# Fox attention: the largest scores over the partitions by GpSimd's partition_all_reduce instead of TensorE's transposes

## The chip, the core and the metric

The kernel runs on one core of a Trainium2 chip, as one launch. The metric is the device time of one execution in microseconds (us); lower is better. A core has TensorE (PE in the profile; its weight loads are the row PEld), VectorE (DVE), ScalarE (ACT), GpSimd (POOL), and SyncE (SP), whose queue issues the DMAs of this kernel. Each engine works through its own list of instructions in order; semaphores hold one engine back until another has come to a point.

## The reference, cut to what matters

The whole is two blocks of a transformer on 1024 tokens of width 1024, all in float32. The second layer of the first block is "Fox": softmax attention of 16 heads of 64 channels, whose scores carry the sums of forget gates.

```python
def fox_layer(x, g_in, w_in, b_f, w_out):
    z = rms_norm(x, g_in) @ w_in
    q, k, v, f_logit, gate = split_cols(z, ODD_SPLITS)
    log_cum = jnp.cumsum(jax.nn.log_sigmoid(f_logit + b_f), axis=1)
    o = causal_block_attention(q, k, v, log_cum=log_cum)    # by heads
    return x + (o * jax.nn.silu(gate)) @ w_out

def causal_block_attention(q, k, v, log_cum):    # for a block of queries
    s = jnp.einsum('bqhd,bkhd->bhqk', qi, k) * scale
    s = s + ci[..., :, None] - lc_t[..., None, :]
    s = jnp.where(mask, s, -jnp.inf)
    p = jax.nn.softmax(s, axis=-1)    # over the keys
    return jnp.einsum('bhqk,bkhd->bqhd', p, v)
```

The softmax subtracts the largest score of each query before the exponential. Here the scores stand turned: keys on the partitions, queries along the free dimension. So "the largest of a query" is a maximum over 128 partitions.

## The kernel before

The attention goes in 16 units. Unit u takes one pair of heads p = u // 2 and one half of the queries g = u % 2 (512 of 1024). A unit with even u has 4 blocks of 128 keys, one with odd u has 8, for each of two heads h. Beside the attention TensorE computes the projections that the following pairs of heads need, in "quads": products of 512x512x512 done as seven matrix products j = 0 to 6 each (a Strassen scheme), four matmuls to a product. The quad of unit u makes what a later unit works on.

How a unit runs:

- TensorE writes the scores of a block into one of four ring banks. VectorE (line 2059, `empty`) or, for blocks wholly below the diagonal, ScalarE (line 2008) adds the gate's term and writes them into SBUF, `sx(g, h, b, lo)`.
- VectorE (`largest`, line 2075) keeps the larger of each block and what it has, so that `MR[h]` holds 128 partitions x 512 queries. The last one signals `kmax_done`.
- TensorE (`pe_fox_turn_largest`) turns `MR[h]` in four 128x128 pieces into bank 4 + h. VectorE (line 2165) reduces each to one negated maximum per query, in `MX`. TensorE (`pe_fox_spread_largest`) turns these columns, broadcast to 128 columns, back into bank 4 + h, where every partition then holds the negated maximum of each query. These transposes are recorded at line 175, in a group of eight for each step and unit. Quads 2 and 3 stand between the two.
- VectorE (`dve_fox_move`, line 2107) adds bank 4 + h to the scores in SBUF, ScalarE (line 2016) takes the exponential in place, GpSimd (lines 2201 and 2205) sums the blocks into `SU[h]`.
- In the next unit's turn TensorE multiplies the exponentials with V (`pe_fox_values(u - 1)`) and sums `SU` over the partitions (`pe_fox_sums`), and VectorE divides (lines 2115 to 2126).

What sets the order is written out by hand, a list for each engine:

- TensorE: scores of u with quad 0 or 1 in between; in odd units the turning of V (also line 175, eight transposes); values and sums of u - 1; turn the largest; quads 2 and 3; spread the largest; quads 4, 5 and 6; in odd units quad 0 of u + 1.
- VectorE: `dve_fox_largest(u)`; quad 1; gates in odd units (line 1871); division of u - 1; the two reductions; quads 2 and 3; additions for h = 0; quad 4 (lines 1832 and 1833); additions for h = 1; quads 5 (line 1835) and 6 (line 1838). A quad's product stays in one of two banks, 6 and 7, until VectorE has taken it, and TensorE waits for that.
- ScalarE: scores of u (line 2008); quad 0's copy (line 1809); the copies of the turned V in odd units; exponentials of both heads; in even units the tanh of the gates (line 1815).
- GpSimd: the left factors of quad u + 1 (`pool_left`, lines 1847 to 1852), then the sums of unit u. Before `pool_left` it waits for weights, which SP's queue loads when an earlier quad is done.

Scores, exponentials and V of a unit lie in two sets of buffers, by u % 2. Unit 15 has no quad; its place is taken by matmuls of the output projection.

Of the kernel before, what the change touches and what calls it, by code (L numbers as in the profile page):

```python
# [100 lines left out]
def program(nc, x, xt, positions, e_g_in, e_w_in, e_g_q_a, e_w_q_up, e_g_kv_a, e_w_kv_up, e_sinks, e_w_out,  # L101
# [5 lines left out]
    with ctx:  # L107
# [66 lines left out]
        def tr(o, a):  # L174
            return pe.transpose(o, a, ident)  # L175
# [1403 lines left out]
        LEFT = [[tiled(e, 4) for e in s3] for s3 in LEFT]  # L1579
        RIGHT = [tiled(WR[3][:, 0:2048], 4), tiled(WR[3][:, 2048:4096], 4), tiled(A[:, X0:X0 + 2048], 4)]  # L1580
        MR = [scr(40 + 2 * h, 512) for h in range(2)]
        SU = [scr(44 + 2 * h, 512) for h in range(2)]
        RC, MKT = scr(48, 512), scr(50, 512)
        GX = [scr(52 + 2 * n, 512) for n in range(2)]
        LC, NLC = scr(24, 1024), scr(28, 1024)
        NLK = tiled(XB[2][:, 0:128], 8)
        ONEF = XB[2][:, 128:192]
        MX = XB[2][:, 192:200]
        bfc = stats(1)
        d_wf, d_bf = d_xt[3].again(), d_xt[4].again()  # L1590
        wf_zero = event("gate_weights_zeroed")
# [4 lines left out]
        last_sums, tanh_done = p_turned.again(), pt_a.again()  # L1596
        quad_made, quad_a, quad_v = lat_proj.again(7 * 15), lat_sq.again(15), lat_eps.again(7 * 15)
        left_made, right_made = lat_root.again(15), lat_normed.again(4)
        kmax_done, kmax_turned, m_known, m_spread = (e.again() for e in (sw_max, sw_turned, sw_added, ws_done))
        st_moved, st_exp, st_sum, st_pv, st_out = (e.again() for e in (pt_v, sw_exp, sw_out, pv_done, og_done))  # L1600
        vt_turned, vt_a = q_turned.again(), qt_a.again()
        gates_done = sw_gr.again()
# [308 lines left out]
                    m = tr(bank(4 + half)[:, 128 * j:128 * j + 128], VT[:, 128 * t:128 * t + 128])  # L1911
                m.then_inc(vt_turned.sem, 1)

        def pe_fox_turn_largest(u):

            for h in range(2):
                P.wait_ge(kmax_done, 2 * u + h + 1)
                if u:
                    P.wait_ge(st_moved, fox_chunks_before(u - 1, h) + len(fox_chunks(u - 1)))
                else:  # L1920
                    P.wait_ge(lc_out, 1)
                P.wait_ge(vt_a, 2 * ((u + 1) // 2) - 1 + h)
                for j in range(4):
                    m = tr(bank(4 + h)[:, 128 * j:128 * j + 128], MR[h][:, 128 * j:128 * j + 128])
                m.then_inc(kmax_turned.sem, 1)

        def pe_fox_spread_largest(u):

            for h in range(2):
                P.wait_ge(m_known, 2 * u + h + 1)  # L1930
                for j in range(4):
                    m = tr(bank(4 + h)[:, 128 * j:128 * j + 128], MX[:, 4 * h + j:4 * h + j + 1].to_broadcast([128, 128]))
                m.then_inc(m_spread.sem, 1)

        def pe_fox():
            meet(P, out1_over)
            pe_shares(1, bank(7), WF, 1)
            pe_forget(0)
            pe_forget(1)
            for w, n in (("k", 0), ("q", 1), ("k", 1)):  # L1940
                pe_fox_unit((w, 0, n))
            P.wait_ge(decay_done, 2)
            for b in range(8):
                m = pe.transpose(bank(5)[:, 16 * b:16 * b + 16], LC[0:16, 128 * b:128 * b + 128], ident[0:16, 0:16])
            m.then_inc(lc_turned.sem, 1)
            for u in range(FOX_STEPS):
                blocks, quad = fox_blocks(u), u < QUADS
                for c in range(len(blocks) // 4):
                    pe_fox_scores(u, blocks[4 * c:4 * c + 4])
                    if quad and u == 0:  # L1950
                        pe_quad(u, c)
                    elif quad and u % 2 == 0:
                        pe_quad(u, 1, c, 2)
                    elif quad and c < 3:
                        pe_quad(u, c // 2, c % 2, 2)
                if u % 2:
                    pe_fox_turn_values(u // 2)
                    if quad:
                        pe_quad(u, 1, 1, 2)
                if u:  # L1960
                    pe_fox_values(u - 1)
                    pe_fox_sums(u - 1, fox_free(("d", u - 1)))
                pe_fox_turn_largest(u)
                if quad:
                    pe_quad(u, 2)
                    pe_quad(u, 3)
                else:
                    pe_fox_out_ahead(1, 1)
                pe_fox_spread_largest(u)
                if quad:  # L1970
                    for j in range(4, 7):
                        pe_quad(u, j)
                    if u % 2:
                        pe_quad(u + 1, 0)
                else:
                    pe_fox_out_ahead(0, 1)
                    pe_fox_out_ahead(0, 0)
            P.wait_ge(quad_v, 7 * QUADS)
            pe_fox_values(15)
            pe_fox_out_ahead(1, 0, range(0, 4))  # L1980
            pe_fox_sums(15, bank(7))
            pe_fox_out_ahead(1, 0, range(4, NK))
# [28 lines left out]
        def act_fox_exp(u, h):  # L2011
            g = u % 2
            for i, (b, n, lo) in enumerate(fox_chunks(u)):
                C.wait_ge(st_moved, fox_chunks_before(u, h) + i + 1)
                w = sx(g, h, b, lo, n)
                act.activation(w, w, ACT.Exp).then_inc(st_exp.sem, 1)  # L2016

        def act_fox():
            meet(C, out1_over)
            act_shares(1, FS[1], bank(7))  # L2020
            C.wait_ge(ff_biased, 3)
            cs(act.activation(NLC[0:16, :], NLC[0:16, :], ACT.Exp, scale=-1.0))
            cs.done()
            act.activation(NLC[0:16, :], NLC[0:16, :], ACT.Ln, bias=1.0).then_inc(ff_exp.sem, 1)
            for w, n in (("q", 0), ("k", 0), ("q", 1), ("k", 1)):
                act_fox_unit((w, 0, n))
            C.wait_ge(lc_out, 1)
            for u in range(FOX_STEPS):
                act_fox_scores(u, fox_blocks(u))
                if u < QUADS and (u % 2 or u == 0):  # L2030
                    act_quad_first(u)
                if u % 2:
                    C.wait_ge(vt_turned, u)
                    C.wait_ge(st_pv, u - 1)
                    act.activation(VF[:, 0:4, :], tiled(bank(4), 4), ACT.Copy).then_inc(vt_a.sem, 1)
                    C.wait_ge(vt_turned, u + 1)
                    act.activation(VF[:, 4:8, :], tiled(bank(5), 4), ACT.Copy).then_inc(vt_a.sem, 1)
                act_fox_exp(u, 0)
                act_fox_exp(u, 1)
                if u % 2 and u < QUADS:  # L2040
                    act_quad_first(u + 1)
                if u % 2 == 0:
                    act_gate_tanh(u // 2)
            C.wait_ge(gates_done, 16)
            act_out_squares(out2, 0, None)
# [82 lines left out]
        def dve_fox():  # L2128
# [23 lines left out]
            for u in range(FOX_STEPS):  # L2152
                dve_fox_largest(u)
                if u < QUADS and u % 2 == 0:
                    dve_quad(u, 1)
                if u % 2:
                    if u < QUADS:
                        dve_quad(u, 1)
                    for n in range(2):
                        dve_fox_gate(u // 2, n)  # L2160
                if u:
                    dve_fox_out(u - 1)
                for h in range(2):
                    V.wait_ge(kmax_turned, 2 * u + h + 1)
                    vec.tensor_reduce(MX[:, 4 * h:4 * h + 4], tiled(bank(4 + h), 4), AXX, MAX,
                                      negate=True).then_inc(m_known.sem, 1)
                if u < QUADS:
                    dve_quad(u, 2)
                    dve_quad(u, 3)
                dve_fox_move(u, 0)  # L2170
                if u < QUADS:
                    dve_quad(u, 4)
                dve_fox_move(u, 1)
                if u < QUADS:
                    dve_quad(u, 5)
                    dve_quad(u, 6)
# [7 lines left out]
        def pool_fox():  # L2184
# [3 lines left out]
            for u in range(FOX_STEPS):  # L2188
                g = u % 2
                if u + 1 < QUADS:  # L2190
                    pool_left(u + 1)
                for h in range(2):
                    for i, (b, n, lo) in enumerate(fox_chunks(u)):
                        G.wait_ge(st_exp, fox_chunks_before(u, h) + i + 1)
                        if i == 0 and u:
                            fox_made(G, ("d", u - 1))
                        for c in range(b, b + n):
                            s, su = sx(g, h, c, lo)[:, 0, :], SU[h][:, lo:512]
                            if c == 0:
                                if g == 0:  # L2200
                                    gs(pool.tensor_copy(su, s))
                                continue
                            if c > 1 or g == 0:
                                gs.done()
                            m = pool.tensor_tensor(su, sx(g, h, 0, 0)[:, 0, :] if g and c == 1 else su, s, ADD)  # L2205
                            if c < 4 * g + 3:
                                gs(m)
                            else:
                                m.then_inc(st_sum.sem, 1)
# [2023 lines left out]
```

## Time and profile before

| what | us |
|---|---|
| median of 3 runs | 2378.22 |
| lowest and highest of them | 2377.42 and 2380.63 |
| profiled execution, span from first to last instruction | 2377.0 |
| of it, Fox attention | about 650 to 1205 |
| TensorE busy over the span | 2293.3 |

The profile gives no time for the profiled execution beside its span, which lies 1.2 us under the median of the timed runs. Times in the timeline count from the start of the span. A group in a timeline is a run of like instructions: its start, the time from the first's start to the last's end, and in brackets how long the engine idled before it and for whom. In the chain of waits, each piece is what the end of the kernel waited for at that time.

### The profile page before, as it was taken

What the parts mean: (1) busy time and instruction counts of PE and PEld (TensorE: products, weight loads), DVE (VectorE), ACT (ScalarE), POOL (GpSimd) and SP (SyncE); (2) the same over time, 40 slices, a digit from 0 to 9 for tenths busy, and PEclk for the clock granted to TensorE, in tenths of its full rate; (3) what the DMA queues carried; (4) which work ended last, traced back from release to release, by engine and by line L of the source; (5) the groups of instructions that cost most, each with busy time, mean ns of one, the idle gap of its engine ahead of it and who ended that gap; (6) DMA issues with size and microseconds to landing.
All of it is one profiled execution on the core that took longest, in us unless ns stands there. A gap on an engine that the chain in (4) does not pass through costs nothing.

```text
span 2377.0 us, 26007 instructions
## 1 busy us (share of the span) xinstructions
PE 2293.3 (96%) x9753; PEld 1335.1 (56%) x9753; DVE 1268.5 (53%) x2617; ACT 580.5 (24%) x1341; POOL 654.2 (28%) x533
## 2 busy tenths in 40 slices
PE   8899999999999999999999999999999999969996
PEld 4676657664444444444444566774464464457884
DVE  4544424454477787776764546667541144652217
ACT  2344433331122222212121211112110031111115
POOL 1000000025435445345346000001752105512215
PEclk9999999999999999999999999999999999979998
DMA  7000210032011101011025310111343012287976
GB/s 239 1 1 1 89 36 1 1 108 98 24 29 36 31 23 36 18 36 36 18 89 168 111 36 14 45 36 40 129 170 123 0 71 99 99 294 233 313 241 264
DMA packets 134973, 204.38 MB, mean 86 GB/s; under 512 B 17480, under 2 KB 75720, under 8 KB 134840
## 3 DMA queue, kind: packets, MB, share of 16 engines
q1 hardware_dynamic: 127208, 183.61, 23.1%
q0 software_dynamic: 6768, 18.80, 2.9%
q8 instruction: 80, 1.31, 0.2%
q14 instruction: 53, 0.43, 0.1%
q10 hardware_dynamic: 864, 0.22, 0.0%
HBM read 172.26 MB, written 36.19 MB: 88 GB/s over the span
## 4 chain that ended last, share of the span: by engine, by line
PE 88%; DVE 4%; POOL 3%; DMA 2%; issue 2%; ACT 1%; SPq 0%; POOLq 0%; ACTq 0%; DVEq 0%
PE banks L172 82%; PE banks L175 6%; DMA arena<-x_scratch 1%; POOL arena L1474 1%; POOL arena L1492 0%; DVE arena L931 0%; POOL arena L1469 0%; POOL arena L260 0%; POOL arena L1475 0%; POOL out_dram L3679 0%; POOL arena L1477 0%; DMA x_scratch<-arena,slots 0%; DVE arena L2075 0%; DVE arena L470 0%; DMA out_dram<-arena 0%
## 5 line engine op out<-in xcount | busy, mean ns | idle before, releaser
L172 PE MATMUL banks<-arena 128*128 128x512 f32 (+13 forms) x8203 | 2148.2, 451 | 39.2 <-DVE arena L483 10.5
L172 PEld LDWEIGHTS banks<-arena 128*128 128x128 f32 (+4 forms) x8203 | 1174.4, 182 | 919.3 <-issue 829.4
L175 PE MATMUL banks<-arena 128*128 128x128 f32 (+2 forms) x1456 | 206.2, 277 | 23.4 <-DMA arena<-x_scratch,slots 6.4
L175 PEld LDWEIGHTS banks<-arena 128*128 128x128 f32 (+2 forms) x1456 | 166.4, 140 | 89.2 <-issue 65.7
L260 POOL TENSOR_TENSOR arena<-arena 128x1 f32<-128x1 f32 (+1 forms) x93 | 78.4, 843 | 454.9 <-DVE arena L2741 311.8
L2205 POOL TENSOR_TENSOR arena<-arena 128x512 f32<-128x512 f32 (+3 forms) x160 | 154.4, 967 | 166.0 <-ACT arena L2016 146.4
L1469 POOL TENSOR_TENSOR arena<-arena 128x512 f32<-128x512 f32 x4 | 9.3, 2320 | 574.6 <-PE banks L175 455.1
L2016 ACT ACTIVATE arena<-arena 128x512 f32<-128x512 f32 (+4 forms) x160 | 81.6, 576 | 314.4 <-DVE arena L2107 313.3
L2075 DVE TENSOR_TENSOR arena<-arena 128x512 f32<-128x512 f32 (+3 forms) x160 | 105.1, 714 | 28.4 <-ACT arena L2008 28.3
L2107 DVE TENSOR_TENSOR arena<-arena,banks 128x512 f32<-128x512 f32 (+4 forms) x160 | 89.6, 625 | 1.1 <-PE banks L175 1.1
L2059 DVE SCALAR_TENSOR_TENSOR arena<-banks,arena 128x512 f32<-128x512 f32 (+3 forms) x128 | 61.4, 540 | 36.5 <-PE banks L172 36.5
L931 DVE TENSOR_REDUCE arena<-banks 128x1 f32<-128x128 f32 (+7 forms) x64 | 48.1, 756 | 39.2 <-PE banks L172 38.7
L916 ACT ACTIVATE arena<-banks,arena 128x128 f32<-128x128 f32 (+7 forms) x64 | 47.3, 740 | 77.7 <-DVE arena L931 50.3
L2115 DVE RECIPROCAL arena<-banks 128x512 f32<-128x512 f32 x15 | 50.2, 3348 | 11.0 <-PE banks L172 11.0
L1139 DVE SCALAR_TENSOR_TENSOR arena<-arena,banks 128x256 f32<-128x256 f32 (+1 forms) x64 | 22.8, 398 | 57.5 <-PE banks L172 57.5
L1217 ACT ACTIVATE arena<-banks 128x512 f32<-128x512 f32 x32 | 19.0, 595 | 135.9 <-PE banks L175 135.7
L3582 POOL DMA_INDIRECT arena<-x_scratch,slots x21 | 21.9, 1041 | 103.2 <-PE banks L175 90.8
L2773 DVE SCALAR_TENSOR_TENSOR arena<-banks,arena 128x128 f32<-128x128 f32 x32 | 9.2, 288 | 68.2 <-ACT arena L2695 68.1
L1106 ACT ACTIVATE arena<-arena 128x256 f32<-128x256 f32 (+1 forms) x64 | 31.1, 487 | 55.9 <-DVE arena L1148 55.9
L794 DVE SCALAR_TENSOR_TENSOR arena<-arena,banks 128x128 f32<-128x128 f32 x64 | 18.3, 285 | 46.5 <-ACT arena L790 46.5
L776 DVE COPY arena<-banks 128x128 f32<-128x128 f32 (+3 forms) x48 | 23.3, 486 | 35.8 <-PE banks L175 35.8
L1232 ACT ACTIVATE arena<-arena 128x1024 f32<-128x1024 f32 x16 | 16.9, 1057 | 103.2 <-DVE arena L1428 43.2
(348 smaller groups left out, 1769.2 us busy)
## 6 DMA issues: line engine op xcount, KB each, us to landing
arena<-in_w_gate_up_dram SPq DMA_DIRECT2D x17, 2048.0 KB, 10.9
x_scratch<-arena SPq DMA_DIRECT2D x40, 512.0 KB, 2.9
arena<-in_w_down_dram SPq DMA_DIRECT2D x17, 1024.0 KB, 12.2
arena<-in_o_w_in_dram SPq DMA_DIRECT2D x32, 512.0 KB, 5.4
arena<-x_scratch SPq DMA_DIRECT2D x32, 512.0 KB, 6.1
arena<-in_x_dram SPq DMA_DIRECT2D x16, 512.0 KB, 7.1
arena<-in_w_in_dram SPq DMA_DIRECT2D x16, 512.0 KB, 7.2
arena<-in_w_xkv_dram SPq DMA_DIRECT2D x4, 2048.0 KB, 11.7
```

Source lines behind the costliest of these rows:

```text
L172: return pe.matmul(o, a, b, start=start, stop=stop)
L175: return pe.transpose(o, a, ident)
L260: return pool.tensor_tensor(y, v, mhalf[:, 0:v.shape[1]], ALU.pow)
L916: act.activation(mla.weights(s, h)[:, 0:n], bank(2 * h, 2)[:, 0:n], ACT.Exp, bias=a8[:, h:h + 1], accum_out=a8[:, 2 + h:3 + h]).then_inc(e ...
L931: vec.tensor_reduce(a8[:, h:h + 1], bank(2 * h, 2)[:, 0:n], AXX, MAX, negate=True).then_inc(mx_done.sem, 1)
L1106: act.activation(sw3[:, h, lo:256], sw3[:, h, lo:256], ACT.Exp, bias=a8[:, h:h + 1], accum_out=a8[:, 4 + h:5 + h])
L2016: act.activation(w, w, ACT.Exp).then_inc(st_exp.sem, 1)
L2059: vec.scalar_tensor_tensor(sx(g, h, b, lo)[:, 0, :], fox_bank(key)[:, lo:512], NLK[:, b, 2 * p + h:2 * p + h + 1], MKT[:, 0:512 - lo], ADD ...
L2075: m = vec.tensor_tensor(mr, sx(g, h, 0, 0)[:, 0, :] if g and b == 1 else mr, s, MAX)
L2107: vec.tensor_tensor(w, w, tiled(bank(4 + h)[:, lo:512], 1).to_broadcast([128, n, 512 - lo]), ADD).then_inc(st_moved.sem, 1)
L2115: vec.reciprocal(RC, fox_bank(("d", u))).then_inc(ring_v.sem, 1)
L2205: m = pool.tensor_tensor(su, sx(g, h, 0, 0)[:, 0, :] if g and c == 1 else su, s, ADD)
```

## The change

For each unit and head GpSimd runs one `partition_all_reduce` with the maximum from `MR[h]` into `ML[h]`, so that every partition holds the largest score of each query. ScalarE copies it, times -1, into bank 4 + h, from where VectorE adds it as before. The two steps of TensorE, the reductions of VectorE and `MX` go. On GpSimd the calls stand behind `pool_left(u + 1)` and ahead of the sums of u; on ScalarE the copies stand ahead of the exponentials of u. The wait for the bank to be free moves from TensorE to ScalarE. Quads 2 to 6 now follow each other on TensorE.

```diff
         MR = [scr(40 + 2 * h, 512) for h in range(2)]
+        ML = [scr(58, 512), XB[2][:, 512:1024]]
...
-        MX = XB[2][:, 192:200]
...
-        def pe_fox_turn_largest(u):
-
-            for h in range(2):
-                P.wait_ge(kmax_done, 2 * u + h + 1)
...
-                for j in range(4):
-                    m = tr(bank(4 + h)[:, 128 * j:128 * j + 128], MR[h][:, 128 * j:128 * j + 128])
-                m.then_inc(kmax_turned.sem, 1)
-
-        def pe_fox_spread_largest(u):
-
-            for h in range(2):
-                P.wait_ge(m_known, 2 * u + h + 1)
-                for j in range(4):
-                    m = tr(bank(4 + h)[:, 128 * j:128 * j + 128], MX[:, 4 * h + j:4 * h + j + 1].to_broadcast([128, 128]))
-                m.then_inc(m_spread.sem, 1)
...
-                pe_fox_turn_largest(u)
                 if quad:
-                    pe_quad(u, 2)
-                    pe_quad(u, 3)
-                else:
-                    pe_fox_out_ahead(1, 1)
-                pe_fox_spread_largest(u)
-                if quad:
-                    for j in range(4, 7):
+                    for j in range(2, 7):
                         pe_quad(u, j)
                     if u % 2:
                         pe_quad(u + 1, 0)
                 else:
+                    pe_fox_out_ahead(1, 1)
                     pe_fox_out_ahead(0, 1)
                     pe_fox_out_ahead(0, 0)
...
+        def act_fox_spread(u, h):
+
+            C.wait_ge(m_known, 2 * u + h + 1)
+            if u:
+                C.wait_ge(st_moved, fox_chunks_before(u - 1, h) + len(fox_chunks(u - 1)))
+            else:
+                C.wait_ge(lc_out, 1)
+            C.wait_ge(vt_a, 2 * ((u + 1) // 2) - 1 + h)
+            act.activation(bank(4 + h), ML[h], ACT.Copy, scale=-1.0).then_inc(m_spread.sem, 1)
...
+                for h in range(2):
+                    act_fox_spread(u, h)
                 act_fox_exp(u, 0)
                 act_fox_exp(u, 1)
...
-                for h in range(2):
-                    V.wait_ge(kmax_turned, 2 * u + h + 1)
-                    vec.tensor_reduce(MX[:, 4 * h:4 * h + 4], tiled(bank(4 + h), 4), AXX, MAX,
-                                      negate=True).then_inc(m_known.sem, 1)
                 if u < QUADS:
                     dve_quad(u, 2)
                     dve_quad(u, 3)
...
                 if u + 1 < QUADS:
                     pool_left(u + 1)
+                for h in range(2):
+                    G.wait_ge(kmax_done, 2 * u + h + 1)
+                    if u:
+                        G.wait_ge(m_spread, 2 * u + h - 1)
+                    pool.partition_all_reduce(ML[h], MR[h], 128, bass.bass_isa.ReduceOp.max).then_inc(m_known.sem, 1)
                 for h in range(2):
                     for i, (b, n, lo) in enumerate(fox_chunks(u)):
```

## Rows read from the trace of the kernel before

**Rows 1.** The page: busy time of TensorE; clock in 40 slices; last chain by engine.

```profile
PE 2293.3 (96%) x9753; PEld 1335.1 (56%) x9753; DVE 1268.5 (53%) x2617; ACT 580.5 (24%) x1341; POOL 654.2 (28%) x533
...
PEclk9999999999999999999999999999999999979998
...
PE 88%; DVE 4%; POOL 3%; DMA 2%; issue 2%; ACT 1%; SPq 0%; POOLq 0%; ACTq 0%; DVEq 0%
```

**Rows 2.** Busy time by stretches: stretch, length, then each engine, clock, DMA share, GB/s.

```profile
650.00:1205.00 555.00, 551.16 (x1950) 249.00 (x1948) 411.39 (x644) 140.94 (x261) 230.34 (x219) 1.00 0.13 37
854.00:927.00 73.00, 73.00 (x262) 33.03 (x261) 55.69 (x86) 18.36 (x34) 31.60 (x30) 1.00 0.11 29
```

**Rows 3.** Chain of waits in order of time, one pair of units: start, length, what.

```profile
808.66 1.03 PE banks L175 x8
...
816.56 0.87 PE banks L175 x8
...
839.87 1.03 PE banks L175 x8
...
845.78 1.02 PE banks L175 x8
846.80 6.87 PE banks L172 x16
853.67 0.87 PE banks L175 x8
...
881.26 1.03 PE banks L175 x8
```

**Rows 4.** Timeline of VectorE (start, length, line, operation, count, idle before), units 5 to 7.

```profile
841.82 3.29 DVE L2075 TENSOR_TENSOR arena<-arena 128x512 f32<-128x512 f32 x8
...
874.30 5.31 DVE L2075 TENSOR_TENSOR arena<-arena 128x384 f32<-128x384 f32 x6
...
894.71 1.67 DVE L2107 TENSOR_TENSOR arena<-arena,banks 128x512 f32<-128x512 f32 x4
...
900.37 0.69 DVE L1838 TENSOR_TENSOR arena<-arena,banks 128x512 f32<-128x512 f32 x1 [2.74 <-PE banks L172]
...
914.42 3.29 DVE L2075 TENSOR_TENSOR arena<-arena 128x512 f32<-128x512 f32 x8
```

**Rows 5.** Timeline of ScalarE, unit 6 into unit 7.

```profile
868.32 0.60 ACT L1809 ACTIVATE arena<-banks 128x512 f32<-128x512 f32 x1 [4.08 <-PE banks L172]
...
901.09 1.15 ACT L1815 ACTIVATE arena<-arena 128x512 f32<-128x512 f32 x2 [4.12 <-DVE arena L1838]
902.15 2.40 ACT L2008 ACTIVATE arena<-banks,arena 128x512 f32<-128x512 f32 x4
```

**Rows 6.** Groups by line on GpSimd, whole kernel: count, busy, mean ns, idle before.

```profile
L1475 POOL TENSOR_TENSOR arena<-arena 128x512 f32<-128x512 f32 x15 | 19.0, 1264 | 0.0
...
L2201 POOL COPY arena<-arena 128x512 f32<-128x512 f32 x16 | 9.7, 609 | 116.6 <-ACT arena L2016 116.6
```

**Rows 7.** Timeline of GpSimd, units 5 and 6, and unit 15 at the end.

```profile
856.69 16.09 POOL L2205 TENSOR_TENSOR arena<-arena 128x512 f32<-128x512 f32 x14 [17.25 <-ACT arena L2016]
872.75 1.45 POOL L1847 TENSOR_TENSOR arena<-arena 128x512 f32<-128x512 f32 x1
...
877.60 1.33 POOL L1852 TENSOR_TENSOR arena<-arena 128x512 f32<-128x512 f32 x1
...
1215.87 19.83 POOL L2205 TENSOR_TENSOR arena<-arena 128x512 f32<-128x512 f32 x14 [26.14 <-ACT arena L2016]
```

**Rows 8.** Timeline of VectorE in unit 15: the last maxima, the last reciprocal.

```profile
1203.36 1.83 DVE L2075 TENSOR_TENSOR arena<-arena 128x384 f32<-128x384 f32 x5
...
1238.04 3.36 DVE L2119 RECIPROCAL arena<-banks 128x512 f32<-128x512 f32 x1 [0.44 <-PE banks L172]
```

**Rows 9.** TensorE late in the kernel: clock by stretches, and its timeline there.

```profile
2086.00:2094.00 8.00, 6.17 (x46) 0.87 1.01 381
2094.00:2102.00 8.00, 0.76 (x9) 0.50 1.00 331
...
2098.36 0.76 PE L172 MATMUL banks<-arena 128*128 128x128 bf16 x9 [5.06 <-DVE arena L3427]
```

More of the change, by code:

```diff
@@ L1598, in program @@
         left_made, right_made = lat_root.again(15), lat_normed.again(4)
-        kmax_done, kmax_turned, m_known, m_spread = (e.again() for e in (sw_max, sw_turned, sw_added, ws_done))
+        kmax_done, m_known, m_spread = (e.again() for e in (sw_max, sw_added, ws_done))
         st_moved, st_exp, st_sum, st_pv, st_out = (e.again() for e in (pt_v, sw_exp, sw_out, pv_done, og_done))
@@ L1912, in pe_fox_turn_values @@
                 m.then_inc(vt_turned.sem, 1)
-        def pe_fox_turn_largest(u):
-            for h in range(2):
-                P.wait_ge(kmax_done, 2 * u + h + 1)
-                if u:
-                    P.wait_ge(st_moved, fox_chunks_before(u - 1, h) + len(fox_chunks(u - 1)))
-                else:
-                    P.wait_ge(lc_out, 1)
-                P.wait_ge(vt_a, 2 * ((u + 1) // 2) - 1 + h)
-                for j in range(4):
-                    m = tr(bank(4 + h)[:, 128 * j:128 * j + 128], MR[h][:, 128 * j:128 * j + 128])
-                m.then_inc(kmax_turned.sem, 1)
-        def pe_fox_spread_largest(u):
-            for h in range(2):
-                P.wait_ge(m_known, 2 * u + h + 1)
-                for j in range(4):
-                    m = tr(bank(4 + h)[:, 128 * j:128 * j + 128], MX[:, 4 * h + j:4 * h + j + 1].to_broadcast([128, 128]))
-                m.then_inc(m_spread.sem, 1)
         def pe_fox():
@@ L1962, in pe_fox @@
                     pe_fox_sums(u - 1, fox_free(("d", u - 1)))
-                pe_fox_turn_largest(u)
                 if quad:
-                    pe_quad(u, 2)
-                    pe_quad(u, 3)
-                else:
-                    pe_fox_out_ahead(1, 1)
-                pe_fox_spread_largest(u)
-                if quad:
-                    for j in range(4, 7):
+                    for j in range(2, 7):
                         pe_quad(u, j)
```

## The prediction

> **What bounds the kernel now.** I read the page first. TensorE is busy 96% of the span, and 88% of the chain that ended last is its work [rows 1]. Then the busy time by stretches: the Fox attention runs from about 650 to 1205 us, and in it TensorE is busy 551 of 555 us; in a stretch of 73 us in its middle it is busy all of it at a granted clock of 1.00, while VectorE works 55.7, GpSimd 31.6 and ScalarE 18.4 us [rows 2]. So in this stage time goes down only if TensorE gets less to do, and up as soon as it has to wait. The chain in order of time shows the pieces that the change removes: the groups of eight 128x128 matmuls on line 175 [rows 3]. One pair of units lasts from 808.66 to 881.26, that is 72.6 us. It holds five such groups. The one at 839.87 is the turning of V, which stays. The others are, for each unit, "turn the largest" (1.02 and 1.03 us) and "spread the largest" (0.87 us). Between turn and spread lie quads 2 and 3, 6.87 us, which hide VectorE's TENSOR_REDUCE.
>
> Below, K is the time at which VectorE has the last row of maxima of a unit, the end of its line 2075. For the odd unit 5 that is 841.82 + 3.29 = 845.1, for the even unit 6 874.30 + 5.31 = 879.6, for the odd unit 7 917.7 [rows 4]. So K to K is 34.5 us from odd to even and 38.1 from even to odd, 72.6 together. TensorE turns the maxima at 845.78, less than a microsecond behind K.
>
> **The change, part by part.** Removed from TensorE: per pair 1.02 + 0.87 + 1.03 + 0.87 = 3.79 us [rows 3], over 8 pairs 30.3 us, all of it on the path. The floor of a pair falls to 72.6 - 3.8 = 68.8 us. VectorE loses its two reductions per unit, which were hidden; they bring nothing by themselves.
>
> Added on ScalarE: two copies of 128x512 into PSUM per unit. The nearest row is its copy out of PSUM, 0.60 us [rows 5]; the other direction is not in the trace, and I take 0.6; twice that would add 0.6 to each of the legs below, some 9 us in all, and a shorter one would give that back. It is 2.4 us in a pair on an engine with over 50 us idle, so its busy time costs nothing; the latency counts in the legs below.
>
> Added on GpSimd: two calls of partition_all_reduce on 128x512, each of a length that I call t. No row shows such a call. From below: it must read 512 columns and write 512 columns, two passes of the copy on line 2201 at 0.609, so 1.2 us [rows 6]. From above: if the 128 rows are folded one after the other, 127 passes of a two-input operation at 1.264 us are 160 us [rows 6]. Between them: a pairwise fold of 128 rows has seven steps, 7 x 1.264 + 0.609 = 9.5 us. I take t = 9.5 as the estimate, since its step, the larger of two tiles of 128x512, is the nearest that GpSimd does in this trace; both ends stay for the range.
>
> The Trainium skill speaks against the call: its "GPSIMD Engine Reference", section 3.2, gives 247.7 us for a reduction along the partition axis of 128x2048; a quarter of that would be 62 us here, an estimate from that page. No run here shows it, and it is a neighbouring instruction, not this one. By that the kernel would take some 4.1 ms. The same page, section 2.1, gives about 6 us for the first call of a loaded routine; by that 6 us would come on top, once.
>
> What is queued behind the new waits: on VectorE the additions wait for the copy, and behind them stand quads 4, 5 and 6 of the unit, for whose banks TensorE waits. On ScalarE the copy waits for GpSimd, and behind it stand the exponentials, the first quad's copy, the tanh and the copies of the next unit's scores. On GpSimd the calls wait for K, and behind them stand the sums of the unit and then the left factors of the unit after next. SP's queue isn't touched: its weight loads wait for quads only.
>
> So there are two legs, each with two calls in it.
>
> From odd to even, over GpSimd: it can start the calls of the even unit only after the two calls of the odd one, its sums (16.09 us) and the left factors (872.75 to 877.60 + 1.33, 6.2 us) [rows 7]. That is 2t + 22.3 us where 34.5 passed before. The way over VectorE and TensorE has about the same length and isn't added.
>
> From even to odd, over VectorE and ScalarE: two calls, the copy 0.6, the additions of the second head 1.67, quads 5 and 6 at 0.69 each [rows 4], the two tanh 1.15, then the copies of the odd unit's scores and what follows up to K, 902.15 to 917.7, 15.6 us [rows 5]: 2t + 20.5 with a tenth for signals, where 38.1 passed before.
>
> A pair by this chain takes 42.8 + 4t. It meets TensorE's new floor of 68.8 at t = 6.5, and the old 72.6 at t = 7.45. With t = 9.5 the legs are 41.3 and 39.5, 6.8 and 1.4 us longer than before. Sixteen units have seven of the first and eight of the second: 7 x 6.8 + 8 x 1.4 = 58.8 us.
>
> At the end, unit 15: K is 1203.36 + 1.83 = 1205.2 and the reciprocal behind the last sums starts at 1238.04, K + 32.8 [rows 8]. GpSimd's sums there take 19.83 us [rows 7]; with the calls ahead they end at K + 19 + 19.8, and with half a microsecond for TensorE's two sums that is K + 39.3, 6.5 us later, into the next stage.
>
> Sum: 58.8 + 6.5 = 65 us on a profiled span of 2377.0. The median lies 1.2 us above that span, so 2377 + 1.2 + 65 = 2443 us. 0.2%, about 5 us, is what a measurement of this kernel can tell from no change.
>
> One price isn't in the sum. TensorE would idle some 7 us in every odd unit. Late in this kernel TensorE was busy 6.17 of 8 us from 2086 on, then idle 5.06 us up to 2098.36, and the granted clock was 0.87 in that stretch and 0.50 (1.2 GHz) in the next [rows 9]. Here the clock is 1.00 throughout. If it falls in the gaps, the scores behind them come later; this lies on the upper side.
>
> **Rivals.** First, faster: a call is short. Up to t = 6.5, five passes of 1.264, the chain is under TensorE's floor and the whole 30.3 us stay, 2378.2 - 30.3 = 2348 us; where the turn itself waited for K, in the first unit and the last, up to 3 more may come (an estimate), 2345. For it: seven steps through memory are not needed if a call folds its values between one read and one write, and 1.2 us is what these two alone cost. It decides at 7.45 us per call, a tenth of a microsecond each way being 3 us. Against it: GpSimd's two-input pass takes twice its copy [rows 6], so steps cost time there, and none of them moves values between partitions.
>
> Second, the fold is far slower than my steps: from t = 18, legs 58.3 and 56.5, that is 7 x 23.8 + 8 x 18.4 + 23.5 at the end = 337 us and 2715 us, up to t = 160, where the same sum gives 4.9 ms more. For it: 127 dependent steps is the plain way. Against it: two legs of that kind would make the stage mostly waits.
>
> Third, the waits of the copy on ScalarE cost something by themselves, with short calls: behind the copy ScalarE's exponentials and tanh come in the same order as before, and it waits for VectorE up to that point anyway, as the 17.25 us show that GpSimd idles before 856.69 until ScalarE's exponentials [rows 7]. So I give it no chance of its own.
>
> **How the numbers follow.** Forecast, calls between 7.6 and 18 us, 2443 at 9.5: 0.37, own range 2385 to 2715. The first rival: 0.42 faster, at 2345 to 2373. Between them, within 0.2%: 0.03. The second: 0.18. The sides together: 0.42 faster, 0.03 the same, 0.55 slower; slower is the likelier side, and I take its middle case. The range from 2345 to 2715 leaves out the second rival.
>
> **What would show it.** The rows of GpSimd's new instruction: their length is the whole question; under 6.5 us the forecast falls. If I am right, TensorE's 100% in the middle stretch falls to about 85%, its waits there name VectorE (line 1829 to 1835 or its bank), VectorE's additions wait for ScalarE's copies, ScalarE's copies for GpSimd, and GpSimd's sums begin right behind the second call, without their 17 us of idle time. If the faster rival is right, a pair takes 68.8 us with TensorE still at 100%, and GpSimd's calls are over well before TensorE is through with quad 5. A pair time other than 42.8 + 4t with the measured t (or 68.8, if that is longer) would show the legs wrong, whatever the sign. Slower rows on VectorE beside the calls, or a granted clock under 1.00, would be prices that I left out.

## The result, and the profile after

The changed kernel takes 2361.3 us (median of 4 runs, 2360.9 to 2364.4) where the kernel before took 2378.8 in the same comparison: a ratio of 0.9932, 95% interval 0.9920 to 0.9943. It is 17.5 us faster. The prediction was 2443, slower, with 0.42 for faster, at 2345 to 2373 and by its working at 2348. The profiled execution has a span of 2359.9 us.

The new instruction first, from the views of single lines on GpSimd (2191 is the TENSOR_TENSOR of the sums; durations in ns: shortest, median, longest; POOLq is GpSimd's queue):

```profile
L2177 POOLq MODIFY_POOL_CONFIG  x32: 1/8/13, 663.3 to 1179.7; - x32
L2191 POOLq MODIFY_POOL_CONFIG  x32: 11/50/88, 675.7 to 1192.7; - x32
L2177 POOL PARTITION_ALL_REDUCE arena<-arena x32: 1802/1871/2338, 668.8 to 1190.9; - x32
```

A call on 128x512 takes 1.87 us, not 9.5. The timeline of GpSimd for units 5 and 6, which answers to [rows 7]:

```profile
843.93 3.59 POOL L2177 PARTITION_ALL_REDUCE arena<-arena  x2 [5.88 <-issue]
854.58 16.18 POOL L2191 TENSOR_TENSOR arena<-arena 128x512 f32<-128x512 f32 x14 [7.07 <-ACT arena L1989]
870.73 1.58 POOL L1847 TENSOR_TENSOR arena<-arena 128x512 f32<-128x512 f32 x1
...
875.22 1.40 POOL L1852 TENSOR_TENSOR arena<-arena 128x512 f32<-128x512 f32 x1
882.48 3.59 POOL L2177 PARTITION_ALL_REDUCE arena<-arena  x2 [5.86 <-issue]
887.31 0.61 POOL L2187 COPY arena<-arena 128x512 f32<-128x512 f32 x1 [1.25 <-ACT arena L1989]
895.04 2.75 POOL L2191 TENSOR_TENSOR arena<-arena 128x384 f32<-128x384 f32 x3 [7.12 <-issue]
...
913.92 1.80 POOL L2177 PARTITION_ALL_REDUCE arena<-arena  x1 [5.95 <-issue]
```

Two calls take 3.59 us. But GpSimd idles some 5.9 us before a pair of calls and 7 us before the first TENSOR_TENSOR behind them; a COPY (887.31) runs in between without that. From one odd unit's calls to the next, 843.93 to 913.92, are 70.0 us with hardly a gap: some 43 us of work, 26 us of these idle times, and a wait of 1.25. On the mean of six such pairs, from unit 1's calls at 702.02 to unit 13's at 1124.43, it is 70.4.

Then TensorE, in the chain of waits in order of time (start, length, what), answering to [rows 3]:

```profile
901.88 0.70 DVE arena L2044
...
908.14 0.66 DVE arena L2060 x2
...
911.28 0.67 DVE arena L1824
911.96 0.66 DVE arena L1871 x2
...
913.08 3.35 DVE arena L2100
...
916.46 0.87 DVE arena L2108
...
918.02 0.69 DVE arena L1826
...
918.76 53.12 PE banks L172 x160
971.88 0.70 DVE arena L2044
```

The groups of eight at line 175 for turning and spreading are gone. A stretch of 53 us is TensorE's alone, but in each odd unit the chain now runs over VectorE: the last scores (line 2044), the maxima (2060), the gates (1871), the reciprocal (2100), and at last quad 2's bank (1826), for which TensorE waits. GpSimd's calls do not stand on this chain. The view of who waited for whom, on TensorE from 700 to 1180 us (total, times, longest):

```profile
PE banks L172 <- DVE arena L1826: 8.1, 7, 2.4
```

The turning of V stays in every odd unit, so it marks the pairs: it starts at 694.60 in unit 1 and at 1130.20 in unit 13 of the kernel before, at 691.17 and 1115.67 of the changed one. That is 72.60 and 70.75 us a pair, where I had 68.8 as TensorE's floor. Of the 17.1 us by which the span is shorter, 3.4 lie ahead of unit 1, 11.1 in these six pairs and 2.6 behind unit 13.

### The profile page after: what moved, and what is told of

It reads as the page before. It is cut to its first block, busy times and chain, and to the rows that moved or that the text cites. A ratio compares the mean times of both kernels' runs of the same rounds, so it can differ in the third digit from the quotient of the medians.

```text
span 2359.9 us, 25622 instructions
## 1 busy us (share of the span) xinstructions
PE 2270.2 (96%) x9497; PEld 1310.6 (56%) x9497; DVE 1274.5 (54%) x2585; ACT 599.0 (25%) x1373; POOL 725.3 (31%) x565
## 3 DMA queue, kind: packets, MB, share of 16 engines
q8 instruction: 78, 1.28, 0.2%
## 4 chain that ended last, share of the span: by engine, by line
PE 83%; DVE 8%; issue 3%; POOL 3%; DMA 1%; ACT 1%; SPq 0%; POOLq 0%; DVEq 0%; ACTq 0%
PE banks L172 78%; PE banks L175 5%; DVE arena L2100 1%; DVE arena L2044 1%; DVE arena L2060 1%; DMA arena<-x_scratch 1%; POOL arena L1474 1%; POOL arena L1492 0%; DVE arena L931 0%; POOL arena L1469 0%; DVE arena L2108 0%; POOL arena L1475 0%; DVE arena L3621 0%; POOL arena L260 0%; DMA x_scratch<-arena,slots 0%
## 5 line engine op out<-in xcount | busy, mean ns | idle before, releaser
L2191 POOL TENSOR_TENSOR arena<-arena 128x512 f32<-128x512 f32 (+3 forms) x160 | 162.7, 1019 | 131.8 <-issue 70.9
L175 PE MATMUL banks<-arena 128*128 128x128 f32 (+2 forms) x1200 | 172.4, 277 | 21.8 <-DMA arena<-x_scratch,slots 6.6
L175 PEld LDWEIGHTS banks<-arena 128*128 128x128 f32 (+2 forms) x1200 | 138.2, 141 | 66.1 <-issue 53.9
L2060 DVE TENSOR_TENSOR arena<-arena 128x512 f32<-128x512 f32 (+3 forms) x160 | 122.4, 824 | 24.8 <-ACT arena L1981 24.8
L2177 POOL PARTITION_ALL_REDUCE arena<-arena x32 | 58.8, 1879 | 97.8 <-issue 82.7
L1999 ACT ACTIVATE banks<-arena 128x512 f32<-128x512 f32 x32 | 19.2, 602 | 249.9 <-POOL arena L2177 249.9
L3675 POOL DMA_INDIRECT x_scratch<-arena,slots x16 | 25.4, 1586 | 59.3 <-DVE arena L3902 49.8
```

What stands on the lines that cost most here:

```text
L2060: m = vec.tensor_tensor(mr, sx(g, h, 0, 0)[:, 0, :] if g and b == 1 else mr, s, MAX)
L2177: pool.partition_all_reduce(ML[h], MR[h], 128, bass.bass_isa.ReduceOp.max).then_inc(m_known.sem, 1)
```

## The experiments

Three theories stood against each other for the 12.8 us that are missing from 30.3. A: VectorE's order, in which quad 2 stands behind a division. B: contention, GpSimd's additions beside VectorE's operations on two tiles of SBUF, pushed there by the idle times around the calls. C: GpSimd's own cycle of 70.0 to 70.4 us.

| run | us | ratio to before, 95% | us a pair |
|---|---|---|---|
| before | 2378.8 | | 72.60 |
| changed | 2361.3 | 0.9932 (0.9920 to 0.9943) | 70.75 |
| e1 quad 2 first | 2367.6 | 0.9953 (0.9936 to 0.9969) | 71.61 |
| e2 no call | | | 69.50 |
| e3 no call, quad 2 first | | | 71.45 |
| e4 calls twice | 2418.7 | 1.0165 (1.0148 to 1.0182) | 78.68 |
| e5 left factors on VectorE | 2360.6 | 0.9923 (0.9909 to 0.9936) | 70.47 |
| e6 before, left factors on VectorE | 2387.8 | 1.0044 (1.0028 to 1.0059) | 74.66 |
| e7 before, small calls added | 2379.0 | 1.0003 (0.9994 to 1.0013) | 72.60 |
| e8 copy for call | | | 69.52 |
| e9 left factors behind the calls | 2358.4 | 0.9915 (0.9902 to 0.9929) | 70.06 |
| e10 the same, odd ones on VectorE | 2355.7 | 0.9904 (0.9889 to 0.9919) | 69.61 |
| e11 the same, calls twice | 2377.9 | 1.0000 (0.9991 to 1.0010) | 71.90 |

The last column is worked out as above, from the turning of V in units 1 and 13, six pairs apart; it is read from one profiled execution of each. In e2, e3 and e8 the maximum is left out and the work of later stages depends on the values, so only the Fox stage is read.

**e1: quad 2 ahead of the division.**

```diff
+                if u % 2 and u < QUADS:
+                    dve_quad(u, 2)
                 if u:
                     dve_fox_out(u - 1)
                 if u < QUADS:
-                    dve_quad(u, 2)
+                    if u % 2 == 0:
+                        dve_quad(u, 2)
                     dve_quad(u, 3)
```

> The changed kernel with one step of VectorE moved: in odd units it takes quad 2 out of its bank ahead of the division of the unit before, not behind it. Theory A (VectorE's order): in the odd units TensorE, freed of turning and spreading, waits 0.5 to 2.4 us for quad 2's bank, since VectorE stands in the 3.3 us reciprocal; with quad 2 first these waits go, the pair falls from 70.6 to 68.8 to 69.2 us, and the time from 2361 to about 2349. Theory B (contention): GpSimd's code loads push its sums and left factors under VectorE's operations on two SBUF tiles, which are longer for that; the wait shrinks but the longer VectorE stays on the path, 2353 to 2357. Theory C (GpSimd's own cycle of calls, code loads, sums and left factors, 70.0 us a pair without a gap, is the bound): a pair can't go under 70.0, so at most 0.6 us a pair, 2356 or more.

Measured: 6 us slower than the changed kernel. That is outside the ranges of A and B; C's "2356 or more" holds it, but does not say why it should be slower. VectorE's timeline in unit 5:

```profile
843.20 0.69 DVE L1826 SCALAR_TENSOR_TENSOR arena<-banks,arena 128x512 f32<-128x512 f32 x1 [1.67 <-PE banks L172]
843.81 3.35 DVE L2100 RECIPROCAL arena<-banks 128x512 f32<-128x512 f32 x1
...
849.19 3.94 DVE L2092 TENSOR_TENSOR arena<-arena,banks 128x1024 f32<-128x1024 f32 x6
...
853.64 0.68 DVE L1833 SCALAR_TENSOR_TENSOR arena<-arena,banks 128x512 f32<-128x512 f32 x1
...
858.09 0.69 DVE L1835 SCALAR_TENSOR_TENSOR arena<-banks,arena 128x512 f32<-128x512 f32 x1
```

VectorE now waits 1.67 us for quad 2, the reciprocal and with it the additions start that much later, and TensorE waits for quads 4 and 5 instead, by its own timeline (in brackets the wait and what ended it):

```profile
854.38 3.70 PE L172 MATMUL banks<-arena 128*128 128x512 f32 x8 [0.92 <-DVE arena L1833]
858.92 11.49 PE L172 MATMUL banks<-arena 128*128 128x512 f32 x38 [0.85 <-DVE arena L1835]
```

Theory A falls as I put it: in the odd unit VectorE's whole list is close to the path, and moving one piece forward pushes another back.

**e2 and e3: no call.** ScalarE copies MR, without the maximum over the partitions.

```diff
-            C.wait_ge(m_known, 2 * u + h + 1)
+            C.wait_ge(kmax_done, 2 * u + h + 1)
...
-            act.activation(bank(4 + h), ML[h], ACT.Copy, scale=-1.0).then_inc(m_spread.sem, 1)
+            act.activation(bank(4 + h), MR[h], ACT.Copy, scale=-1.0).then_inc(m_spread.sem, 1)
...
-                for h in range(2):
-                    G.wait_ge(kmax_done, 2 * u + h + 1)
...
-                    pool.partition_all_reduce(ML[h], MR[h], 128, bass.bass_isa.ReduceOp.max).then_inc(m_known.sem, 1)
```

> The changed kernel without GpSimd's calls: ScalarE copies MR, the maxima of each partition, negated straight into PSUM. The maximum over the partitions is left out. No call and no code load is left on GpSimd, all else stays. Theory A (VectorE's order): the waits for quad 2's bank stay as they are without contention, about 0.5 to 1.2 us in each odd unit, 2353 to 2360. Theory B (contention): line 2060's mean goes back from 0.82 to 0.71 us and the time to 2350 to 2353. Theory C (GpSimd's cycle): GpSimd idles again and the pair reaches 68.8 to 69.2, 2348 to 2350.

> The changed kernel with both edits: no calls on GpSimd (the maximum over the partitions is left out, ScalarE copies MR negated), and quad 2 ahead of the division in odd units. By every theory nothing but TensorE is left in the stage, so a pair of 68.8 us, the floor that the prediction worked out, and 2348. Its difference to the run without calls alone is what VectorE's order costs when GpSimd is out of the way: 0 to 2 by theory C, 5 to 10 by theory A.

Measured: 69.50 us a pair without the call, in the chain of e2 all TensorE's:

```profile
759.73 1.02 PE banks L175 x8
760.75 22.25 PE banks L172 x64
783.00 0.08 issue
783.08 46.15 PE banks L172 x152
829.23 1.02 PE banks L175 x8
```

So the calls and what goes with them cost 1.25 us of the 70.75, and TensorE's floor is 69.5, not 68.8. The waits for quad 2's bank, which theory A expected to stay, are gone from e2's list of TensorE's waits. e3, 71.45, missed its 68.8; it repeats e1 without GpSimd: quad 2 first costs 2 us a pair by itself.

**e4: each call twice.**

```diff
+                    for again in range(1):
+                        gs(pool.partition_all_reduce(ML[h], MR[h], 128, bass.bass_isa.ReduceOp.max))
+                        gs.done()
                     pool.partition_all_reduce(ML[h], MR[h], 128, bass.bass_isa.ReduceOp.max).then_inc(m_known.sem, 1)
```

> The changed kernel with each of GpSimd's calls made twice, so a call takes about 3.8 us in place of 1.9 and a pair has 7.5 us more of it; the result of the maximum is the same. By the prediction's legs (42.8 + 4t = 58 us a pair, under TensorE's 68.8) this costs nothing: 2361. By theory C (GpSimd has no gap: 70.0 us a pair of calls, code loads, sums and left factors) a pair takes 77.5 us, 7 more than now, and the time goes to 2361 + 8 x 7 = 2417. Theories A and B alone, with room left on GpSimd: under 2370.

Measured: 2418.7, 78.68 us a pair, 57 us more than the changed kernel for 7.5 us of calls a pair. Theory C had said 2417. The legs of the prediction (58 us at this length) are refuted; GpSimd has no room left for longer calls. A pair grew by 7.9 us, a little more than the calls.

**e5 and e6: the left factors on VectorE**, in the changed kernel and, as the control, in the one before.

```diff
+        def dve_left(n):
...
+            vs(vec.tensor_tensor(e[0], w[1][0], w[1][1], ADD))
+            vs.done()
+            vs(vec.tensor_tensor(e[1], e[0], w[0][0], SUB))
+            vs(vec.tensor_tensor(w[1][0], w[0][0], w[1][0], SUB))
+            vs.done()
+            vec.tensor_tensor(e[2], w[0][1], e[1], SUB).then_inc(left_made.sem, 1)
...
                     dve_quad(u, 6)
+                if u + 1 < QUADS:
+                    dve_left(u + 1)
...
-                if u + 1 < QUADS:
-                    pool_left(u + 1)
```

These are the four operations of `pool_left`, with its waits, on VectorE.

> The changed kernel with the left factors of the next quad (four additions of 128x512, 5.9 us a unit on GpSimd) moved to VectorE, right behind quad 6 of each unit, where it waits 3 to 4 us for scores. If GpSimd's full cycle (70.0 us a pair, without a gap) and the additions that it pushes under VectorE's cost the 10.7 us by which the stage is longer than without calls, this takes 11.8 us a pair off that cycle, 58 us, and a pair comes near the 69.5 us measured without calls: 2350 to 2353. Rival: VectorE itself is the bound, and 2.8 us more in each unit stand on its way to the maxima: 2361 or more.

> The kernel before the change with the same move of the left factors from GpSimd to VectorE: the control to the run above. TensorE is busy all the time there and GpSimd has 41 us of 72.6 idle, so by the reading that the gain comes from GpSimd's cycle nothing changes, 2378 within 3. If the move helped by itself, by taking GpSimd's additions out from beside VectorE's, it would be 2375 or less; if VectorE is the bound, 2385 or more.

Measured: e5 is as fast as the changed kernel, where 2350 to 2353 was expected, and e6 is 9 us slower than before, where 2378 was expected. Both came out at or near what the rival said, with VectorE's list as the bound. In e5 the waits for quad 2's bank are gone from TensorE's list and others stand there:

```profile
PE banks L172 <- DVE arena L1852: 6.2, 6, 1.1
```

These 6.2 us, 1.0 in each of six odd units, are nearly the whole distance of e5's 70.47 from 69.5. Its timeline of VectorE in unit 5 shows the four additions of 128x512 that stand there:

```profile
855.11 0.74 DVE L1847 TENSOR_TENSOR arena<-arena 128x512 f32<-128x512 f32 x1
855.89 1.64 DVE L1849 TENSOR_TENSOR arena<-arena 128x512 f32<-128x512 f32 x1
857.45 1.75 DVE L1850 TENSOR_TENSOR arena<-arena 128x512 f32<-128x512 f32 x1
859.23 1.64 DVE L1852 TENSOR_TENSOR arena<-arena 128x512 f32<-128x512 f32 x1
```

All four run beside GpSimd's sums. Single rows of these (start, length):

```profile
854.85 0.46 POOL L2205 TENSOR_TENSOR arena<-arena 128x128 f32<-128x128 f32 x1
855.26 1.71 POOL L2205 TENSOR_TENSOR arena<-arena 128x512 f32<-128x512 f32 x1
857.12 1.53 POOL L2205 TENSOR_TENSOR arena<-arena 128x512 f32<-128x512 f32 x1
858.73 1.59 POOL L2205 TENSOR_TENSOR arena<-arena 128x512 f32<-128x512 f32 x1
```

GpSimd's fourth ends at 860.32, and each of VectorE's four ends 0.55 us behind the end of one of GpSimd's: at 855.85, 857.53, 859.20 and 860.87. So here the two engines take turns, operation by operation. VectorE's first takes 0.74 us, since GpSimd's short one was soon over, and the others 1.64 to 1.75. In the even unit the same four cost TensorE nothing. So the place matters.

**e7: the calls' idle times alone**, added to the kernel before.

```diff
                 if u + 1 < QUADS:
                     pool_left(u + 1)
+                G.wait_ge(decay_done, 2)
+                G.wait_ge(kmax_done, 2 * u + 1)
+                gs(pool.partition_all_reduce(scr(58, 512)[:, 0:1], ONEF[:, 0:1], 128, bass.bass_isa.ReduceOp.max))
+                gs(pool.partition_all_reduce(scr(58, 512)[:, 64:128], ONEF, 128, bass.bass_isa.ReduceOp.max))
+                gs.done()
```

> The kernel before the change with two calls of partition_all_reduce in each unit whose results nobody uses, one of 128x1 and one of 128x64, at the place where the change has its calls: the price of the calls' code loads by itself, and how a call's length goes with its columns. If a call's 1.87 us go with the columns, 0.0 and 0.23 us; if most of it is fixed, near 1 us each. GpSimd gets about 26 us of loads and some 4 us of calls a pair beside its 31.6, 61 of 72.6. If the loads cost only when GpSimd has no gap left: 2378 within 3. If they cost by pushing GpSimd's additions under VectorE's, whose last maxima come less than a microsecond ahead of TensorE's turn: 1 to 2.6 us in each odd unit, 2386 to 2399.

Measured: no change, 2379.0 beside 2379.0, so the 2386 to 2399 of the second reading is refuted. GpSimd's timeline:

```profile
884.61 0.38 POOL L2194 PARTITION_ALL_REDUCE arena<-arena  x1 [5.71 <-issue]
884.91 0.84 POOL L2195 PARTITION_ALL_REDUCE arena<-arena  x1
891.20 0.61 POOL L2206 COPY arena<-arena 128x512 f32<-128x512 f32 x1 [5.45 <-issue]
898.76 2.45 POOL L2210 TENSOR_TENSOR arena<-arena 128x384 f32<-128x384 f32 x3 [6.96 <-issue]
```

A call of 128x1 takes 0.38 us, one of 128x64 0.84 (medians of 16; the latter from 0.62 to 1.11), so a part of the 1.87 of 128x512 goes with the columns. The idle times are here too, 5.71 before the calls and 6.96 before the first TENSOR_TENSOR behind them, with the COPY between (the 5.45 us before the COPY end with ScalarE's first exponential, at 891.07). They cost nothing where GpSimd has 41 us of room.

**e8: a copy on GpSimd in place of the call.**

```diff
-                    pool.partition_all_reduce(ML[h], MR[h], 128, bass.bass_isa.ReduceOp.max).then_inc(m_known.sem, 1)
+                    pool.tensor_copy(ML[h], MR[h]).then_inc(m_known.sem, 1)
```

> The changed kernel with a plain copy of 128x512 on GpSimd in place of each call, 0.61 us and no code load before or behind it; the maximum over the partitions is left out, so that later stages, whose work depends on the values, can't be compared: only the Fox stage is read. If the way over GpSimd and ScalarE costs nothing and only the loads and the length of the calls do, a pair takes the 69.5 us measured without calls. If the way over GpSimd costs by itself, 70 to 70.7.

Measured: 69.52. The way over GpSimd and ScalarE is free, and the idle times around it are gone with the call.

**e9 to e11: contention and cycle apart.** e9 changes GpSimd's order in odd units alone; e10 also moves the odd quads' factors to VectorE behind quad 6 of the even unit; e11 is e10 with e4's edit.

```diff
-                if u + 1 < QUADS:
+                if u + 1 < QUADS and g == 0:
                     pool_left(u + 1)
                 for h in range(2):
...
                     pool.partition_all_reduce(ML[h], MR[h], 128, bass.bass_isa.ReduceOp.max).then_inc(m_known.sem, 1)
+                if u + 1 < QUADS and g:
+                    pool_left(u + 1)
```

e10 has this and, for the odd quads, which e9 leaves with GpSimd ahead of the even unit's calls:

```diff
                     dve_quad(u, 6)
+                if u + 1 < QUADS and u % 2 == 0:
+                    dve_left(u + 1)
...
-                if u + 1 < QUADS and g == 0:
-                    pool_left(u + 1)
                 for h in range(2):
```

> The changed kernel with GpSimd's order changed in odd units: the left factors of the next quad behind the two calls, not ahead of them, so they no longer run beside VectorE's last maxima of the odd unit. Nothing is taken off GpSimd. If only the additions beside VectorE's maxima cost (contention): line 2060's mean falls from 0.845 towards 0.75 us, TensorE's waits for quad 2's bank (22 us in seven units) go, and a pair comes to 69.5 to 69.7: 2350 to 2352. If GpSimd's cycle without a gap is the bound: 70.0 a pair stays, 2354 to 2357. If neither is the cause: 2361.

> The run above, with the left factors of odd quads moved from GpSimd to VectorE, behind quad 6 of the even unit, where it waits 3 us for scores (the place of the two in which it cost TensorE nothing before). GpSimd's cycle is 5.9 us shorter, 64 us a pair, and has a gap of 5 us. Both theories, contention and cycle, then give a pair near the 69.5 us measured without calls: 2349 to 2353. If VectorE's fuller list costs by itself, 2356 or more.

> The run above with each call made twice, 7.5 us of calls more a pair. If GpSimd's cycle counts as the sum of its calls, code loads, sums and left factors: 64 + 7.5 = 71.6 us a pair, 2.1 over the 69.5, so about 17 us over the run above, where the same doubling cost 57 us on the changed kernel without a gap on GpSimd. If it is the wait of one unit for its calls that counts, the doubling costs the same 57 us again.

Measured: e9 comes to 70.06 us a pair, with the same work on GpSimd. Its waits for quad 2's bank are no longer in TensorE's list, and VectorE's last eight maxima of unit 5 take what they took before the change [rows 4]; the changed kernel's row stands first:

```profile
836.25 4.36 DVE L2060 TENSOR_TENSOR arena<-arena 128x512 f32<-128x512 f32 x8
```

```profile
832.22 3.29 DVE L2060 TENSOR_TENSOR arena<-arena 128x512 f32<-128x512 f32 x8
```

So the 8.1 us of waits for quad 2's bank are gone, and with them 0.7 of the 1.25 us a pair. In the changed kernel the left factors ran beside these maxima and drew them out, in unit 5 from 3.29 to 4.36 us. (In unit 7 the last eight take 3.29 in the changed kernel too; there the two before them take 2.60, and 1.28 in e9.) The move shifts the calls as well: in unit 5 of the changed kernel the product on line 2108, which ends the division, takes 1.60 us beside a call, and 0.69 in e9. So B is shown for these waits, while its two parts, the factors and the calls, are not separated.

What stays in e9 is of two kinds, by TensorE's waits from 700 to 1180 us (a third line, 0.6 us for ScalarE, is there in e2 as well):

```profile
PE banks L172 <- DVE arena L2044: 2.0, 7, 0.4
PE banks L172 <- DVE arena L1833: 0.8, 1, 0.8
```

The first are waits for VectorE to take the even unit's scores. The second, quad 4's bank, is GpSimd's cycle: in three of the six pairs e9's chain of waits runs over GpSimd's sums, left factors, idle time and calls, as from unit 5 to unit 6:

```profile
868.08 1.42 POOL arena L1847
...
873.78 5.91 issue
879.68 1.81 POOL arena L2177
...
884.43 0.61 DVE arena L1833
...
885.08 15.84 PE banks L172 x52
```

e10 shortens that cycle and comes to 69.61, 0.1 over the floor, with a chain that is TensorE's alone in five of the six pairs. Its median, 2355.7 us, is the lowest of all and 2.7 over the expected range. Of the three runs with a lower median than the changed kernel's, e5, e9 and e10, only e10 has an interval clear of its. GpSimd in units 5 and 6 of e10:

```profile
834.80 3.84 POOL L2191 PARTITION_ALL_REDUCE arena<-arena  x2 [10.42 <-DVE arena L2074]
845.48 1.27 POOL L1861 TENSOR_TENSOR arena<-arena 128x512 f32<-128x512 f32 x1 [6.84 <-issue]
...
873.23 3.59 POOL L2191 PARTITION_ALL_REDUCE arena<-arena  x2 [5.95 <-issue]
...
887.52 2.99 POOL L2207 TENSOR_TENSOR arena<-arena 128x384 f32<-128x384 f32 x3 [7.52 <-issue]
```

In the odd unit the calls start at 834.80, 0.13 us behind the last maxima, though GpSimd idled 10.42 us before; the MODIFY_POOL_CONFIG of this switch stand at 824.57. So the 5.9 us run while it waits. e11 came to 71.90 where the sum of GpSimd's cycle said 71.6, its chain runs over GpSimd in every pair, and the doubling cost 22 us (17 were expected) instead of 57. So that cycle is a sum of calls, idle times, sums and factors. Theories B and C both hold, but not side by side: in the changed kernel nearly all of TensorE's waits are for VectorE's drawn-out list, and GpSimd's cycle, 70.0 us, is the next bound close behind it, which e4, e9 and e11 bring out.

## Why the prediction was wrong

- **The length of a call failed.** I took seven passes of 1.264 us and a copy, 9.5; it is 1.87, near my lower bound of 1.2. Everything slower in the forecast hung on this term. The rows of an engine's elementwise operations [rows 6] did not say what an instruction of another kind costs, and the nearest row was no better than a far one. That the pairwise fold was the middle was a choice without evidence; with bounds of 1.2 and 160 us the sign was open, as the chances of 0.42 and 0.55 said. That 2361 lies in the first rival's 2345 to 2373 is owed to the width of that range: its working, the whole 30.3 us, gave 2348.
- **The gain of the first rival was too large.** "Up to t = 6.5 ... the whole 30.3 us stay" was wrong twice. Of the 3.8 us a pair TensorE got back 3.1 (e2), since its other matmuls take 0.6 us more in a pair without the groups: on line 172 46.15 + 22.25 = 68.4 us in e2's chain, and 67.8 in the kernel before, where the chain has 6.87, 22.44, 4.88, 6.87 and 26.72 in a pair. Some 0.5 of it can be seen in the starts of single matmuls. The next unit's quad 0 is held by VectorE, which takes quad 5 (line 1835; e2's "issue" of 0.08 stands there): its first two matmuls come 0.3 us late in all. And behind the sums, where the turn stood before, quad 2's first matmul takes 0.53 us in place of 0.43, in both units. And the changed kernel loses another 1.25 us a pair to what goes with the calls.
- **The leg over GpSimd lacked the idle times.** From calls to calls it was 2t + 22.3; with the measured t that is 26.0 us, and the trace shows 843.93 to 882.48, 38.55. The difference is the two idle times, 7.07 and 5.86, 12.9 in all. So the prediction's own test, 42.8 + 4t or 68.8 if that is longer, failed: a pair took 70.75. In the Trainium skill, "GPSIMD Engine Reference", section 2.1, the first call of a freshly loaded routine pays about 6 us for loading its code, and I put 6 us "on top, once". The size agrees with the 5.9 us here; but it is paid in every unit, and again, 7 us, on the way back. What the trace shows is a pair of MODIFY_POOL_CONFIG on GpSimd's queue at each switch, 16 to the calls and 16 back, which open these idle times: in unit 6 they stand at 876.81 and 887.94, the latter behind the COPY. With each call doubled (e4) there are 32 and 32 as well, so they go with the switch and not with the call. That a load of code follows them is that page's word; e8 shows only that the idle times belong to the call.
- **The Trainium skill's other figure**, a quarter of 247.7 us for a reduction along the partitions (section 3.2 of that page), is of another instruction: here 1.87 us were measured for the maximum over 128 partitions of 512 columns, a 33rd of it.
- **Contention was left out.** The prediction said at its end that slower rows on VectorE would be a price left out. They came: the maxima on line 2060 have a mean of 0.82 us where the same operations, on line 2075 of the kernel before, had 0.71; in e9 it is 0.74. The other price named there did not come: the granted clock stays at 1.00 from 650 to 1187 us.
- **Right:** that TensorE's time was what counted in this stage before the change, that ScalarE's copy is free (0.602 us each in the changed kernel; e8), and that the median stands over the profiled span by a little over a microsecond.

## What to carry to other kernels

An instruction that no row shows has no middle: measure it by itself, as e7 does where GpSimd has room, before a forecast leans on it, and let a fold of elementwise passes be an upper bound only. Count for an engine that is given a new kind of instruction what the switch to it and back costs, at every switch, and add up its whole cycle, not only the new work: 7.2 us of calls a pair took 33 us of GpSimd's time. When work leaves the bounding engine, look at which other engine's list stands within a few microseconds of it, since that list is the next bound, and mending it is a matter of where the displaced work lands (e10).

## What the runs showed of the hardware

- partition_all_reduce with the maximum: 0.38 us for 128x1, 0.84 for 128x64, 1.87 for 128x512, in float32 (medians).
- Around it GpSimd idles 5.9 us before the first call and 7 us before the first TENSOR_TENSOR that follows, a COPY in between excepted (changed kernel); two calls in a row have no such time between them. The time before the call runs while GpSimd waits for a semaphore: 10.42 us of idle time and a start with the last maxima in e10.
- VectorE's operation on two SBUF tiles of 128x512 takes 0.7 us alone. Beside GpSimd's additions of 128x512 it ends 0.55 us behind the addition that it meets, and so takes up to 1.75; GpSimd's addition grows from 1.27 to as much as 1.71 (e5).
